# A new order for the first loads and partial sums of an eight-core encoder block

### What is the reference?

```python
p = x @ w_in                      # x (16384, 1024), w_in (1024, 8704): B_A|C_A|H_A|U_B|V_B|GATE_A|GATE_B
a = b_a * conv3_centred(c_a * h_a)                       # 1536 channels, depthwise, 3 taps over tokens
bb = gelu(u_b) * (W_s @ layernorm(gelu(v_b)) + b_s)      # per chunk of 128 tokens, 8 heads of 128
mix = (sigmoid(gate_a) * (a @ w_pa) + sigmoid(gate_b) * (bb @ w_pb)) @ w_o
x1 = layernorm(2**0.25 * x + mix)
y = layernorm(2**0.25 * x1 + relu(x1 @ w_ff1)**2 @ w_ff2)
```

### Which lines change?

Both first pieces of chunk 0's weights come through SyncE's queue in fp32 and are cast by ScalarE and VectorE. The rows of `xT` have 1,024 columns, and the halo columns come by a small load of their own with a copy by ScalarE. The opening has four phases: chunk 0 with row chunks 0 and 1, chunk 1 with 0 to 3, chunk 0 with 2 to 7, chunk 1 with 4 to 7. Both chunks spill partial sums, and VectorE adds them back; GpSimd multiplies C by H for both. The B products run in the order of `ca`, ring slots are released earlier, and the V weights are issued right behind block 8. In F2 the first token tile of the last weight blocks waits for each block by itself.

```diff
@@ -35,8 +35,7 @@
 CV_CW0, CV_CW1, CV_CW2, CV_BGA, CV_BGB, CV_VG, CV_VB, CV_L1G, CV_L1B = 0, 12, 24, 36, 44, 52, 60, 68, 76
 NCV = 84
 PIECES = tuple((k, 1) for k in range(8))
-W_PIECES = (((0, 1), (1, 1), (2, 1), (3, 1), (4, 2), (6, 2)), ((0, 2), (2, 2), (4, 2), (6, 2)))
-SPLIT = 3
+W_PIECES = (tuple((k, 1) for k in range(8)), ((0, 1), (1, 1), (2, 1), (3, 1), (4, 2), (6, 2)))
 
 def weight_blocks():
     blocks = []
...
@@ -420,7 +425,11 @@
             wr = [xTB[c]] + (x1bB if c == 0 else [])
             k0, n = PIECES[c]
             r0 = st * 1024 + k0 * 128
-            DMA(pool, xT[:, k0:k0 + n, 0:TH], xT_d[r0:r0 + n * 128, :].rearrange("(p k) n -> p k n", k=n), xT_sem[c], writes=wr)
+            DMA(pool, xT[:, k0:k0 + n, 0:T], xT_d[r0:r0 + n * 128, :].rearrange("(p k) n -> p k n", k=n), xT_sem[c], writes=wr)
+
+        def place_halo(st):
+            OP(act, lambda e: e.activation(out=xT[:, :, T:TH], in_=xhf[:, st * 16:(st + 1) * 16].rearrange("p (k n) -> p k n", k=8), func=AF.Copy),
+               reads=[xhfB], writes=[xhB])
@@ -434,27 +443,38 @@
         def prologue():
             issued.update((0, 1, 3, 4))
             sw = T4[4]
-            DMA(sp, sw.t[:, 0:512], w0_d[0:128, :], sw.ld, writes=[sw.B])
-            for kind, *a in (("x", 0), ("w", 0, 1), ("x", 1), ("w", 0, 2), ("x", 2), ("w", 1, 0), ("w", 1, 1), ("x", 3),
-                             ("w", 1, 2), ("x", 4), ("x", 5), ("w", 1, 3), ("x", 6), ("x", 7), ("w", 0, 3), ("w", 0, 4), ("w", 0, 5)):
+            sB = [Buf(), Buf()]
+            for i in range(2):
+                DMA(sp, sw.t[:, i * 512:(i + 1) * 512], w0_d[i * 128:(i + 1) * 128, :], (sw.ld, sw.st)[i], writes=[sB[i]])
+            sw.B.w = {**sB[0].w, **sB[1].w}
+            for kind, *a in (("x", 0), ("x", 1), ("w", 1, 0), ("w", 1, 1), ("x", 2), ("w", 1, 2), ("x", 3), ("w", 1, 3),
+                             ("w", 0, 2), ("w", 0, 3), ("x", 4), ("w", 0, 4), ("x", 5), ("w", 0, 5), ("x", 6), ("w", 0, 6), ("x", 7), ("w", 0, 7),
+                             ("w", 1, 4), ("w", 1, 5)):
                 if kind == "w":
                     load_w0(*a)
                 else:
                     load_xT(0, *a)
             OP(dve, lambda e: e.memset(regP[:, 0:512], 0.0), writes=[warmB])
             OP(act, lambda e: e.activation(out=junk2[:], in_=regP[:, 0:8], func=AF.Copy), reads=[warmB])
-            OP(act, lambda e: e.activation(out=ring[:, 0, 0:256], in_=sw.t[:, 0:256], func=AF.Copy), reads=[sw.B], writes=[w0B[0][0]])
-            OP(dve, lambda e: e.tensor_copy(out=ring[:, 0, 256:512], in_=sw.t[:, 256:512]), reads=[sw.B], writes=[w0B[0][0]])
+            for i in range(2):
+                OP(act, lambda e, i=i: e.activation(out=ring[:, 0, i * 512:i * 512 + 256], in_=sw.t[:, i * 512:i * 512 + 256], func=AF.Copy), reads=[sB[i]], writes=[w0B[0][i]])
+                OP(dve, lambda e, i=i: e.tensor_copy(out=ring[:, 0, i * 512 + 256:(i + 1) * 512], in_=sw.t[:, i * 512 + 256:(i + 1) * 512]), reads=[sB[i]], writes=[w0B[0][i]])
+            for b in sB:
+                for t in b.r.values():
+                    _merge(sw.B.r, t)
+            DMA(sp, xhf[:], xh_d, sem_xh, writes=[xhfB])
             DMA(sp, colv[:], cv_d, sem_cv, writes=[colvB])
+            place_halo(0)
             PEG([mm(ps[:, 7, :], regP[:, 0:128], regP[:, 0:512], True, True) for _ in range(N_WARM)],
                 reads=[warmB], writes=[bankB[7]], do_tick=False)
             bankB[7].open = False
-            issue(5)
-            for i in (2, 6, 7):
+            for i in (2, 5, 6, 7):
                 issue(i)
             OP(pool, lambda e: e.memset(ones[:], 1.0), writes=[memB])
             OP(pool, lambda e: e.memset(chalf[:, 0:1], -0.5), writes=[memB])
             OP(pool, lambda e: e.memset(chalf[:, 1:2], LN_EPS), writes=[memB])
+
+        def load_v():
             load_big(0)
             DMA(pool, wsTb[:], wsT_d.rearrange("p (h i) -> p h i", h=8), sem_ws, writes=[wsTbB])
 
@@ -483,11 +503,20 @@
                 tmp.H.append(b)
             return tmp
 
-        def conv(ca, hc, cv):
+        def conv_scale(ca, hc, cv, n=3):
+            OP(act, lambda e: e.activation(out=cv.t[:, 0:1024], in_=hc.t[:, 1:1025], func=AF.Identity, scale=colv[:, CV_CW1 + ca:CV_CW1 + ca + 1]),
+               reads=hc.H[0:n] + [hc.B, colvB], writes=[cv.B])
+
+        def conv_edge(hc):
             OP(act, lambda e: e.activation(out=hc.t[:, 0:1], in_=hc.t[:, 1026:1027], func=AF.Copy),
                reads=[hc.H[2]], writes=[hc.H[3]])
-            OP(act, lambda e: e.activation(out=cv.t[:, 0:1024], in_=hc.t[:, 1:1025], func=AF.Identity, scale=colv[:, CV_CW1 + ca:CV_CW1 + ca + 1]),
-               reads=hc.H[0:3] + [hc.B, colvB], writes=[cv.B])
+
+        def conv(ca, hc, cv):
+            conv_edge(hc)
+            conv_scale(ca, hc, cv)
+            conv_taps(ca, hc, cv)
+
+        def conv_taps(ca, hc, cv):
             OP(dve, lambda e: e.scalar_tensor_tensor(out=cv.t[:, 0:1024], in0=hc.t[:, 0:1024], scalar=colv[:, CV_CW0 + ca:CV_CW0 + ca + 1], in1=cv.t[:, 0:1024], op0=ALU.mult, op1=ALU.add),
                reads=hc.H + [hc.B, cv.B, colvB], writes=[cv.B])
             OP(dve, lambda e: e.scalar_tensor_tensor(out=cv.t[:, 0:1024], in0=hc.t[:, 2:1026], scalar=colv[:, CV_CW2 + ca:CV_CW2 + ca + 1], in1=cv.t[:, 0:1024], op0=ALU.mult, op1=ALU.add),
@@ -516,6 +545,26 @@
             hcs = [parts(t4()) for _ in range(4)]
             cvs = [GV[4 + (ca + 2) % 4] for ca in range(4)]
             par = [rq[i // 2][:, (i % 2) * 512:(i % 2 + 1) * 512] for i in range(8)]
+
+            def spill(s, gi):
+                j, half, kind = groups[gi]
+                if kind:
+                    i = 4 * s + 2 * j + half
+                    OP(dve, lambda e: e.tensor_copy(out=par[i], in_=ps[:, gi, :]), reads=[bankB[gi]], writes=[parB[i]])
+                else:
+                    hc = hcs[2 * s + j]
+                    OP(act, lambda e: e.activation(out=hc.t[:, 1 + half * 512:513 + half * 512], in_=ps[:, gi, :], func=AF.Copy), reads=[bankB[gi]], writes=[hc.H[half]])
+
+            def collect(s, gi):
+                j, half, kind = groups[gi]
+                i = 4 * s + 2 * j + half
+                hc = hcs[2 * s + j]
+                c = hc.t[:, 1 + half * 512:513 + half * 512]
+                if kind:
+                    OP(dve, lambda e: e.tensor_tensor(out=par[i], in0=ps[:, gi, :], in1=par[i], op=ALU.add), reads=[bankB[gi], parB[i]], writes=[parB[i]])
+                    OP(pool, lambda e: e.tensor_tensor(out=c, in0=c, in1=par[i], op=ALU.mult), reads=[parB[i], hc.H[half]], writes=[hc.H[half]])
+                else:
+                    OP(dve, lambda e: e.tensor_tensor(out=c, in0=ps[:, gi, :], in1=c, op=ALU.add), reads=[bankB[gi], hc.H[half]], writes=[hc.H[half]])
...
-            for kc in range(SPLIT - 1):
+            def rank1(s, kc, wp, first, last):
                 fns = []
                 for gi in range(8):
-                    fns += part(0, gi, [kc], 0, SPLIT - 1)
-                PEG(fns, reads=[w0B[0][kc], xTB[kc]], writes=bankB)
+                    fns += part(s, gi, [kc], first, last)
+                PEG(fns, reads=[w0B[s][wp], xTB[kc]], writes=bankB)
+
+            rank1(0, 0, 0, 0, 1)
             for gi in range(8):
-                PEG(part(0, gi, [SPLIT - 1], 0, SPLIT - 1), reads=[w0B[0][SPLIT - 1], xTB[SPLIT - 1]], writes=[bankB[gi]])
-                if gi % 2 == 0:
-                    OP(act, lambda e, gi=gi: e.activation(out=par[gi], in_=ps[:, gi, :], func=AF.Copy), reads=[bankB[gi]], writes=[parB[gi]])
+                PEG(part(0, gi, [1], 0, 1), reads=[w0B[0][1], xTB[1]], writes=[bankB[gi]])
+                spill(0, gi)
+            for gi in range(8):
+                PEG(part(1, gi, [0], 0, 3), reads=[w0B[1][0], xTB[0]], writes=[bankB[gi]])
+            for kc in (1, 2):
+                rank1(1, kc, kc, 0, 3)
+            for gi in range(8):
+                PEG(part(1, gi, [3], 0, 3), reads=[w0B[1][3], xTB[3]], writes=[bankB[gi]])
+                spill(1, gi)
+            for gi in range(8):
+                PEG(part(0, gi, [2], 2, 7), reads=[w0B[0][2], xTB[2]], writes=[bankB[gi]])
+            for kc in (3, 4, 5, 6):
+                rank1(0, kc, kc, 2, 7)
+            for gi in (2, 3, 0, 1, 4, 5, 6, 7):
+                PEG(part(0, gi, [7], 2, 7), reads=[w0B[0][7], xTB[7]], writes=[bankB[gi]])
+                collect(0, gi)
+            for gi in (2, 3, 0, 1):
+                PEG(part(1, gi, [4, 5], 4, 7), reads=[w0B[1][4]] + xTB[4:6], writes=[bankB[gi]])
+            extra = halos(0, 2)
+            for gi in (2, 3, 4, 5, 6, 7, 0, 1):
+                fns = part(1, gi, [4, 5, 6, 7][0 if gi >= 4 else 2:], 4, 7)
+                if gi in (7, 0, 1):
+                    PEG(weave(fns, extra), reads=w0B[1][4:] + w0B[0] + [xhB] + xTB, writes=[bankB[gi], bankB[2]])
                 else:
```

(107 more changed lines are left out.)

### What does the profiler show before the change?

The page is one execution under the profiler, slowest core; times in us unless marked ns, Lnnn a source line. Parts: engine busy times, 40 slices in busy tenths (PEclk is TensorE's granted clock), DMA queues, the critical chain, the costliest instruction groups (busy, mean ns, idle before and its releaser), DMA issues.

```text
span 1141.9 us, 15721 instructions; the slowest of 8 cores (1135.9 to 1141.9 us)
## 1 busy us (share of the span) xinstructions
PE 1119.3 (98%) x5582; PEld 546.4 (48%) x5690; DVE 523.7 (46%) x750; ACT 266.6 (23%) x439; POOL 141.0 (12%) x257
## 2 busy tenths in 40 slices
PE   7989999999999999999999999999999999999997
PEld 3445555444444444444455555554444444444444
DVE  1835465322248434512467545642222763442356
ACT  1224323111114333100012343221111343330000
POOL 4302200000011010200120121000000101000000
PEclk9999999999999999999999999999999999999999
DMA  9986676355556674674367439555443717444412
GB/s 142 164 152 130 131 135 121 58 82 84 93 91 97 107 115 79 111 123 74 74 115 143 102 98 185 98 94 83 69 64 53 121 38 127 79 80 81 78 56 92
DMA packets 48219, 114.71 MB, mean 100 GB/s; under 512 B 20496, under 2 KB 20880, under 8 KB 47632
## 3 DMA queue, kind: packets, MB, share of 16 engines
q0 software_dynamic: 25056, 88.23, 47.9%
q1 hardware_dynamic: 23088, 25.48, 8.1%
HBM read 189.33 MB, written 8.39 MB: 173 GB/s over the span
## 4 chain that ended last, share of the span: by engine, by line
PE 93%; DMA 4%; POOL 1%; issue 1%; DVE 0%; ACT 0%; DVEq 0%; POOLq 0%; ACTq 0%
PE ps L264 93%; DMA ring<-wblk 2%; DMA regR<-xT 2%; POOL t L585 0%; POOL regR L150 0%; POOL ring L150 0%; ACT t L502 0%; DVE regQ L911 0%; DVE regQ L916 0%; DVE regQ L583 0%; DVEq L1007 0%; DVE st L930 0%; DVE regQ L928 0%; DVE st L932 0%; DVE t L588 0%
## 5 line engine op out<-in xcount | busy, mean ns | idle before, releaser
L264 PE MATMUL ps<-regR,ring 128*128 128x512 bf16 (+1 forms) x3267 | 651.1, 355 | 10.6 <-DMA regR<-xT 4.2
L264 PEld LDWEIGHTS ps<-regR,ring 128*128 128x128 bf16 x3328 | 318.9, 98 | 325.6 <-issue 15.1
L264 PE MATMUL ps<-ring,regP 128*128 128x512 bf16 (+1 forms) x1035 | 220.5, 372 | 1.5 <-DMA ring<-wblk 0.4
L150 POOL DMA_DIRECT2D ring<-wblk x144 | 77.1, 540 | 701.5 <-PE ps L264 696.7
L264 PEld LDWEIGHTS ps<-ring,regP 128*128 128x128 bf16 x1056 | 103.3, 98 | 118.7 <-issue 0.9
L264 PE MATMUL ps<-regP,ring 128*128 128x512 bf16 x628 | 143.1, 379 | 0.6
L878 DVE TENSOR_TENSOR regP<-t 128x512 bf16<-128x512 f32 x128 | 87.7, 692 | 116.5 <-ACT t L877 116.5
L755 DVE TENSOR_TENSOR t<-ps,t 128x512 f32<-128x512 f32 x64 | 44.1, 691 | 180.3 <-ACT t L753 180.0
L877 ACT ACTIVATE t<-ps 128x512 f32<-128x512 f32 x128 | 75.9, 597 | 136.0 <-PE ps L264 128.1
L264 PEld LDWEIGHTS ps<-regP,ring 128*128 128x128 bf16 x640 | 62.6, 98 | 75.5
L753 ACT ACTIVATE t<-ps,colv 128x512 f32<-128x512 f32 x64 | 43.8, 687 | 189.7 <-PE ps L264 189.7
(11 more groups left out here) (67 smaller groups left out, 483.9 us busy)
## 6 DMA issues: line engine op xcount, KB each, us to landing
ring<-wblk POOLq DMA_DIRECT2D x128, 512.0 KB, 7.6
bigW<-wbig POOLq DMA_DIRECT2D x4, 2048.0 KB, 21.8
regQ<-x SPq DMA_DIRECT2D x16, 512.0 KB, 5.6
y<-regQ SPq DMA_DIRECT2D x15, 512.0 KB, 2.6
ring<-wblk POOLq DMA_DIRECT2D x16, 384.0 KB, 8.7
regR<-xT POOLq DMA_DIRECT2D x16, 256.5 KB, 14.2
ring<-wfirst POOLq DMA_DIRECT2D x6, 256.0 KB, 16.0
t<-ln1g SPq DMA_DIRECT2D x2, 512.0 KB, 6.7
```

The source lines that it names most:

```text
L150: self.items.append(lambda e, out=out, in_=in_, sem=sem: e.dma_start(out=out, in_=in_, transpose=transpose).then_inc(sem, 16))
L264: return lambda e: e.matmul(out, lhsT=l, rhs=r, start=st, stop=sp_)
```

### How long did it take before?

| what | value |
| --- | --- |
| median of 3 runs | 1142.12 us |
| the profiled execution's own time | 1143.57 us |
| span of its slowest core | 1141.9 us |
| TensorE busy | 1119.3 us, 98% |
| VectorE, ScalarE, GpSimd busy | 523.7, 266.6, 141.0 us |
| mean granted clock of that core | 0.995 |
| GpSimd's DMA queue | 88.23 MB, 47.9% of 16 engines |

### Faster or slower?

About level: a run takes 0.28% less time than it did.

The changed kernel takes 1138.47 us (median of 7 runs, 1137.50 to 1139.35); the kernel before, beside it, 1141.86 us (1141.56 to 1142.21). The ratio is 0.9972, with a 95% interval of 0.9962 to 0.9982: 3.4 us less. The profiled execution took 1139.28 us, with a span of 1137.7 us on its slowest core, which is now core 2; core 6, the slowest before, takes 1136.2 us. In some executions the cores of one die show a lower granted clock and the time is some per cent longer; ratios and intervals are of the others alone, while the times given for the experiments are medians over all runs and lie up to 0.2 us above those of the others.

A forecast was written before the change was run, and what follows sets the result against it. TensorE runs without a real gap from about 70 us, so only the time before can move: 4.7 + 1.3 - 0.8 = 5.2 us off the slowest core, stopped a little above the fastest core's 1135.9 us: 1137.2 us, between 1133.5 and 1141.0.

The forecast's parts named there:

- The step that named the V weights' place as the cause: Up to the V weights: ordering block 8 ahead of them saves 2.98 us of wait plus 1.7 us of low clock, 4.7 us.
- the whole sum: Slowest core: 4.7 us at block 8 plus 1.3 us in the opening minus 0.8 us for evictions, 5.2 us gained.
- case for a slower kernel: Doubled GpSimd multiplications before block 8's issue and VectorE additions delay V weights beyond first use: about 1145 us, chance 0.07.
- The 1.27 us in the opening: Wait for the last token rows at 27.4 us on the slowest core; four phases should remove all 1.27 us.
- The cost of two more evictions of partial sums, 0.8 us: Opening: two more evictions of eight banks outlast a one-chunk pass on ScalarE and VectorE, adding an estimated 0.8 us.
- The first wait stays.: After the warm-up matmuls, the 2.90 us wait for the first token rows stays, as they remain GpSimd's first transfer.
- From the slowest core to the maximum of eight: Slowest core gains 5.2 us, but the eight differ in luck, so the maximum ends a little above the fastest core's 1135.9 us.

### Why was the prediction right in size and wrong in its parts?

The forecast was 1137.2 us, in a range of 1133.5 to 1141.0 us, and faster; the kernel takes 1138.47 us, 3.4 us less than 1141.86 us before. The size came out right, but in part by luck: the change held an earlier release of weight buffers to which the prediction gave no part, and without it the kernel is slower than before.

**The main cause.** Up to about 85 us the queue of weight transfers leaves TensorE little slack: on core 4 before the change the DMA share is 0.96 or more in each of six stretches of 4 to 10 us from 36 to 80 us. The change gains by two things together, and neither gains alone. The V weights (2 MB) go behind block 8, and the opening frees the first ring slots earlier, so that block 8 is issued between 41.0 and 43.4 us instead of 44.9 to 48.0 us, about when the queue, now without the V weights, runs empty (from 42 us). With the new opening but the V weights ahead of block 8, the kernel took 1143.85 us: TensorE came earlier and waited up to 4.2 us for block 8, which was used from 63.1 to 65.1 us, as late as before. With the V weights behind block 8 but the old opening, it took 1150.18 us: on core 4 the queue stood empty from about 42 to 49 us, and TensorE waited up to 7.3 us for a later block (block 10) near 84 us, of which an estimated 2 us come from one block more ahead of it in the old order. With the whole change but the slots freed later (block 8 at 45.43 instead of 41.68 us on core 4), it took 1145.76 us. The early slots are thus worth about 7 us to the changed kernel, and the V order about 5 us; the gain is no sum of the two. No run has the early slots without the four phases, so what the phases alone bring is not shown.

**The step that named the V weights' place as the cause, worth 4.7 us on the slowest core.** The prediction took a wait of 2.98 us for block 8, and 1.7 us of low clock behind it, off that core (core 6). There it is right: both are gone, the core's first V matmul runs at 69.58 us instead of 75.16 us, and its span fell by 5.7 us (1141.9 to 1136.2 us), where the whole sum said 5.2. The 4.7 us itself is a little high: the core took 12.55 us from the end of its work at 62.61 us to its first V matmul, and at the full clock these matmuls take 8.10 us (65.39 to 73.49 us on core 3), which leaves 4.4 us. But it was read as a gain of the order alone, and with the order alone the kernel is 8 us slower than before. The prediction did not ask what the queue would do between 42 us and the first free slot once 2 MB of transfers were taken out of it. Its case for a slower kernel named the right place, GpSimd's issue of block 8, but feared the V weights would come late; they were in time in every run, and it was block 10 behind them that came late.

**The 1.27 us in the opening.** This wait for the last token rows was to go. The gain is larger: on the mean core the idle time after the first rows fell from 3.56 to 0.91 us, which is more than the 1.2 us that the mean core gained at block 8. The slowest core of the profile had only 1.50 us of it, probably because it had started on its first rows late, at 8.71 us; it fell to 0.41 us there, and other cores gained up to 5.4 us.

**The cost of two more evictions of partial sums, 0.8 us.** Too large. No core shows a wait for an eviction of the first or second phase; what came instead is 0.41 us on each core for a small copy of halo sums on ScalarE.

**"The first wait stays."** The wait for the first token rows was to be as before. Not quite: TensorE uses these rows at 8.30 us on the mean core, 0.58 us later than before. With the second weight piece back in GpSimd's queue they are used at 7.39 us, so SyncE's second 256 KB take the time from them. The Trainium skill says in "DMA: Bandwidth & Descriptors", section "Issuing engines are not separate DMA queues", that transfers issued by different engines run on the same 16 DMA engines and interleave. This case's trace agrees: 0.9 us for the first rows. The total was no better without it (1139.34 us), since the second rows then came late by about as much: the opening idled 2.07 us instead of 0.91.

**From the slowest core to the maximum of eight.** The profiled pair moved by 4.2 us (1141.9 to 1137.7 us), the medians by 3.4 us. The core that the sum was made for had lost 1.71 us to the low clock that no other core of that execution lost, so its 5.2 us were more than the kernel could gain. The prediction allowed for that by stopping a little above the fastest core's 1135.9 us. That is where the slowest core ended: its span is 1136.0 to 1137.8 us in the seven runs after. But 1135.9 us is a span and the forecast of 1137.2 us a time, and in each of the seven runs the time is 1.5 to 1.6 us longer than the slowest span. The forecast gives no term for this difference, and it is about as large as the 1.3 us by which the forecast was too low. What the slowest core lost beyond the mean core in the profiled run was a late weight piece (1.61 us) in the opening and 1.71 us of low clock there, which five of the eight cores had; the wait of up to 1.4 us for block 10 is not the reason, since without it the time is 1138.46 us.

**The edits that show nothing.** The finer waits in F2 do not show: from the long V stretch near 95 us to the end it is 1042.8 to 1043.8 us before and 1043.1 to 1043.5 us after. For the rows of 1024 columns the effect is not settled: the changed kernel with rows of 1026 columns took 1139.70 us, and the intervals overlap.

### What carries over to other kernels?

When a large transfer is moved back in a queue, ask what the queue will carry in its place: if the next ones wait for buffers to come free, an earlier release is part of the change, and without it the move can cost more than it brings (here the kernel was 8 us slower than before). Where transfers set the pace, time won by compute ahead of a late block is only waited away, and with the low clock after a long wait the kernel can even end slower (1143.85 against 1142.08 us here). So look at the DMA share by stretches for an empty queue before pricing a new order, and test the parts of a change alone before adding up their gains.

### What did the runs show that was not expected?

- A long wait can cost more than itself. Behind a wait of 4.22 us for block 8 (the new opening with the V weights still ahead of the block, core 4) the granted clock was 0.51 and 0.63 in the next two stretches of 2 us, near the 1.2 GHz level, and the matmuls behind it took 9.73 us instead of 8.26 us. With the V weights moved alone, the 32 matmuls behind waits of 3.5 to 7.3 us took 6.1 to 7.5 us instead of 4.81 us on four cores, while a core that waited 3.9 us kept the full clock. The low clock costs time only where matmuls run at it, not where it falls into the wait itself: on core 4 of that run it was 0.50 while TensorE was still idle, from 90 to 92 us.
- Rows of 1026 columns brought no more packets under 512 B than rows of 1024 (20,560 against 20,704 in the whole kernel, the latter with a small halo load besides).
- A second 256 KB load of SyncE at the start delayed the first rows of GpSimd's queue by 0.9 us on the mean core (8.30 against 7.39 us).
